# Spreading block 0's cache scores and values over the next head's projection, its choices over two heads, and reordering the expert dots

**Profile.** One profiled execution on the slowest core, in us unless ns is written; L12 is line 12 of the kernel. 1 busy time (PEld: TensorE's weight loads), 2 busy tenths in 40 slices (PEclk: granted clock), 3 DMA queues, 4 the chain that ended last, 5 costly groups with the idle time before them and its releaser, 6 DMA issues.

```text
span 2641.2 us, 29769 instructions
## 1 busy us (share of the span) xinstructions
PE 2378.9 (90%) x12218; PEld 1723.7 (65%) x12218; DVE 1584.8 (60%) x2490; ACT 503.8 (19%) x830; POOL 653.0 (25%) x464
## 2 busy tenths in 40 slices
PE   7988799988798927989999969999999999999993
PEld 6887559988795416888899969944444444444441
DVE  5545235588887588558925949145554555455558
ACT  5555221435353002101002314000000000000001
POOL 1000000121222254321200211033343434444331
PEclk9878799998899967999999989999999999999997
DMA  9666576686688798999999999999999999999995
GB/s 372 239 217 237 211 272 222 244 306 236 240 321 352 305 400 362 393 419 376 388 376 337 368 424 382 339 383 417 413 410 419 416 411 405 399 411 412 393 406 219
DMA packets 153159, 914.35 MB, mean 346 GB/s; under 512 B 15936, under 2 KB 18112, under 8 KB 53440
## 3 DMA queue, kind: packets, MB, share of 16 engines
q1 hardware_dynamic: 87456, 482.51, 47.6%
q0 software_dynamic: 56064, 404.78, 37.9%
q10 hardware_dynamic: 9504, 25.17, 2.4%
HBM read 886.18 MB, written 26.21 MB: 345 GB/s over the span
## 4 chain that ended last, share of the span: by engine, by line
PE 40%; DMA 34%; DVE 16%; ACT 4%; issue 3%; POOL 3%; SPq 0%; DVEq 0%; ACTq 0%; POOLq 0%
DMA scratch<-peer_v,idx_v 26%; PE bank L1620 14%; PE bank L1454 7%; DVE scratch L2051 5%; DMA cache<-u_tiles 4%; PE bank L1427 4%; PE bank L1603 3%; DVE arena_rounded L1693 3%; DMA arena<-peer_u,idx_u 2%; POOL arena L746 2%; DVE arena L1993 1%; PE bank L1309 1%; PE bank L1311 1%; PE bank L1310 1%; PE bank L1385 1%
## 5 line engine op out<-in xcount | busy, mean ns | idle before, releaser
L1993 DVE CUSTOM_DVE_ANT_0 arena<-arena,x 128x2048 f32<-128x2048 f32 x213 | 485.3, 2286 | 106.0 <-DMA arena<-peer_u,idx_u 105.4
L2051 DVE SCALAR_TENSOR_TENSOR scratch<-scratch,gate 128x2048 f32<-128x2048 f32 x112 | 263.3, 2351 | 375.5 <-DMA scratch<-peer_v,idx_v 375.4
L746 POOL DMA_INDIRECT arena<-peer_u,idx_u x213 | 314.1, 1475 | 622.9 <-DVE dots L1993 580.0
L761 POOL DMA_INDIRECT scratch<-peer_v,idx_v x112 | 226.0, 2018 | 464.5 <-DVE scratch L2051 455.8
L1620 PE MATMUL bank<-scratch,cache 128*128 128x128 f32 x2048 | 242.3, 279 | 28.7 <-DMA cache<-u_tiles 28.7
L1620 PEld LDWEIGHTS bank<-scratch,cache 128*128 128x128 f32 x2048 | 237.3, 195 | 31.0 <-DMA cache<-u_tiles 31.0
L1620 PE MATMUL bank<-scratch,ln_rows 128*128 128x128 f32 x2048 | 239.0, 277 | 14.0 <-DMA ln_rows<-u_tiles 12.2
L1620 PEld LDWEIGHTS bank<-scratch,ln_rows 128*128 128x128 f32 x2048 | 233.9, 193 | 16.3 <-DMA ln_rows<-u_tiles 14.3
L1643 PE MATMUL bank<-ln_rows,scratch 128*128 128x512 f32 x512 | 230.1, 592 | 0.7 <-ACT scratch L1111 0.7
L1643 PE MATMUL bank<-ln_rows,arena 128*128 128x512 f32 x512 | 230.0, 592 | 0.0
L1643 PE MATMUL bank<-cache,arena 128*128 128x512 f32 x512 | 230.0, 592 | 0.0
(11 more groups left out here) (256 smaller groups left out, 3605.0 us busy)
## 6 DMA issues: line engine op xcount, KB each, us to landing
arena<-w_heads SPq DMA_DIRECT2D x96, 1024.0 KB, 6.0
ln_rows<-u_tiles SPq DMA_DIRECT2D x64, 1024.0 KB, 8.1
cache<-u_tiles SPq DMA_DIRECT2D x64, 1024.0 KB, 7.9
ln_rows<-peer_v SPq DMA_DIRECT2D x64, 1024.0 KB, 9.7
cache<-peer_v SPq DMA_DIRECT2D x64, 1024.0 KB, 9.0
arena<-w_out SPq DMA_DIRECT2D x24, 1024.0 KB, 7.8
arena<-w_q SPq DMA_DIRECT2D x24, 1024.0 KB, 4.8
scratch<-w_out SPq DMA_DIRECT2D x8, 1024.0 KB, 9.6
```

The costliest lines, as they stand in the source:

```text
L746: pool.indirect_dma_start(out=u_row[slot], out_offset=None, in_=peer_u, in_offset=bass.IndirectOffsetOnAxis(ap=idx_u[:, p % 2, k:k + 1], a ...
L761: pool.indirect_dma_start(out=v_row[slot], out_offset=None, in_=peer_v, in_offset=bass.IndirectOffsetOnAxis(ap=idx_v[:, q % 2, k:k + 1], a ...
L1993: dve.tensor_tensor_reduce(u_row[slot], u_row[slot], x1[:, 0 if p < H else 2, :], 1.0, 0.0, ALU.mult, ALU.add, dots[:, p % 2, k:k + 1]).th ...
L2051: dve.scalar_tensor_tensor(out=residual2, in0=v_row[slot], scalar=coef[:, GROUPS_DENSE + q, k:k + 1], in1=residual2, op0=ALU.mult, op1=ALU ...
```

**Timings so far.**

| | before |
|---|---|
| time, median of 3 | 2641.68 us (2639.62 to 2644.88) |
| the profiled execution's own time | 2642.95 us |
| its span in the profile | 2641.2 us |
| TensorE busy | 2378.9 us (90%) |
| VectorE busy | 1584.8 us (60%) |
| ScalarE busy | 503.8 us (19%) |
| GpSimd busy | 653.0 us (25%) |
| DMA | 914.35 MB, mean 346 GB/s |
| chain of waits that ended last | PE 40%, DMA 34%, DVE 16%, ACT 4%, issue 3%, POOL 3% |

**Reference program.**

```python
h = x @ w_in                                  # q, k, v of both kinds of attention
o_diff = diff_attention(...)                  # softmax(q1 k1) - lam * softmax(q2 k2), block-causal
o_sb = stick_breaking_attention(...)          # suffix sums of softplus, strictly causal
x = layer_norm(ALPHA * x + concat(o_diff, o_sb) @ w_out)
# experts
s1, i1 = top_k(scores of 128 keys, 16); s2, i2 = top_k(the other 128 keys, 16)
top, pos = top_k(s1[:, None] + s2[None, :], 16);  eidx = 128 * i1 + i2;  g = softmax(top)
act = gelu(dot(x, peer_u[eidx])) * g
x = layer_norm(ALPHA * x + sum(act * peer_v[eidx]))
```

**Change tried.** For block 0, `turn` and `values0` of a head, which followed the next head's projection, now run among the units of the projection one head further on, and `stream_scores` and `past_scores` of the current head stand between its units too; ScalarE's and VectorE's orders and the loads follow. Two choices of block 0 (`choose(0, 2)` and `choose(0, 3)`), which stood behind a head, are interleaved with two heads each. The dots are placed anew: 36 instead of 48 beside the heads, up to 62 instead of 84 by the residuals, 104 instead of 128 before block 1's and 2's choices, 24 instead of 12 among the choices, and 168 instead of 180 before the pass over `peer_v`.

```diff
-TOGETHER = H * K + 52
+TOGETHER = H * K + 40
...
-DOTS_A_HEAD = 6
-DOTS_BESIDE_HEADS = H * DOTS_A_HEAD
-DOTS_TO_RESIDUALS = 84
-DOTS_WITH_CHOICE = 4
-
-CHOICES_AT = {1: 2, 3: 3}
-DOTS_BEFORE_HOT = H * K + 3 * DOTS_WITH_CHOICE
+DOTS_BY_HEAD = (6, 9, 12, 15, 18, 24, 30, 36)
+DOTS_BESIDE_HEADS = DOTS_BY_HEAD[-1]
+DOTS_TO_RESIDUALS = (44, 50, 56, 62)
+DOTS_TO_CHOICE = 104
+DOTS_WITH_CHOICE = 6
+
+CHOICE_HEADS = {2: 2, 4: 3}
+DOTS_BEFORE_HOT = DOTS_TO_CHOICE + 4 * DOTS_WITH_CHOICE
...
             def attend0(h):      # ScalarE
-                ahead = h + 1 < H
-
-                act.wait_ge(pastT_scored, h + 1)
-                act.activation(pastT, pastT_ps, ACT.Copy).then_inc(pastT_copied, 1)
-                exp_scores(0, h)
-                if ahead:
-                    round_w(h + 1, 6)
-                    round_w(h + 1, 7)
-                soften(0, h)
+                ahead, later = h + 1 < H, h + 2 < H
                 if ahead:
                     round_w(h + 1, 8)
                     round_w(h + 1, 9)
-                exp_sticks(0, h)
+
+                act.wait_ge(pastT_scored, h + 1)
+                act.activation(pastT, pastT_ps, ACT.Copy).then_inc(pastT_copied, 1)
                 if ahead:
                     round_w(h + 1, 10)
                     round_w(h + 1, 11)
+                if h > 0:
+                    copy_weights(0, h - 1)
+                exp_scores(0, h)
+                if h > 0:
+                    copy_outputs(0, h - 1)
+                soften(0, h)
...
-                copy_weights(0, h)
-                copy_outputs(0, h)
...
             for h in range(H - 1):      # TensorE
                 own_scores0(h)
-                for j in range(STREAMS):
-                    stream_scores(h, j)
-                project_rows(h + 1, {1: partial(past_scores, h)})
+                streams = [partial(stream_scores, h, j) for j in range(STREAMS)]
+                among = {0: streams[0:3], 1: streams[3:6], 2: streams[6:8], 4: [partial(past_scores, h)]}
+                if h > 0:
+                    among[3] = [partial(turn, 0, h - 1)]
+                    among[5] = [partial(values0, h - 1, 0)]
+                    among[6] = [partial(values0, h - 1, 1)]
+                project_rows(h + 1, among)
                 project_v0(h + 1)
                 turn_rows(h + 1)
-                turn(0, h)
-                for kind in range(2):
-                    values0(h, kind)
...
             def attend0(h):      # VectorE
-                ahead = h + 1 < H
+                ahead, later = h + 1 < H, h + 2 < H
+                if ahead:
+                    for u in range(8, UNITS):
+                        low_w(h + 1, u)
                 read_scores(0, h)
-                if ahead:
-                    low_w(h + 1, 6)
-                    low_w(h + 1, 7)
                 weigh_probs(0, h)
...
-            for h in range(H):
-                attend1(h)
-                if h in CHOICES_AT:
-                    choose(0, CHOICES_AT[h])
+            def attend_and_choose(h0, h1, j):
+
+                steps = chain(attend1(h0), attend1(h1))
+
+                def rows(every=False):
+                    for _ in range(2 * UNITS if every else 2):
+                        next(steps, None)
+
+                choose(0, j, rows)
+
+            def attend_alone(h):
+                for _ in attend1(h):
+                    pass
+
+            attend_alone(0)
+            attend_and_choose(1, 2, 2)
+            attend_and_choose(3, 4, 3)
+            for h in range(5, H):
+                attend_alone(h)
...
-            for n, upto in enumerate((56, 64, 72, 78)):
+            for n, upto in enumerate(DOTS_TO_RESIDUALS):
+                dots_upto(upto)
                 add_residual(1, n, out_banks(n), OUT_ORDER_1.index((n, 3)) + 1)
-                dots_upto(upto)
             ln1_moments(1)
-            dots_upto(81)
             ln1_shift(1)
-            dots_upto(DOTS_TO_RESIDUALS)
             ln1_affine(1, 0)
             ln1_affine(1, 1)
-            dots_upto(PLACES * K // 2)
-            choose(1, 0)
+            dots_upto(DOTS_TO_CHOICE)
+            for j in range(4):
+                dots_and_choice(DOTS_TO_CHOICE + (j + 1) * DOTS_WITH_CHOICE, 1, j)
             weigh(H - 1)
-            for j in range(1, 4):
-                dots_and_choice(H * K + j * DOTS_WITH_CHOICE, 1, j)
```

More of the change, by code:

```diff
@@ L18 @@
 from functools import partial
+from itertools import chain
 import concourse.bass as bass
@@ L112, in u_before, with picks_by_head @@
     return max((m for m in range(i) if u_slot(m) == u_slot(i)), default=None)
+def picks_by_head(h):
+    return range((DOTS_BY_HEAD[h - 2] if h > 1 else 0) // K, DOTS_BY_HEAD[h - 1] // K) if h > 0 else range(0)
 def group_at(p):
@@ L525, in _ @@
                 load_x(1, half)
-            for h in range(1, H):
-                load_past(h, (0, 1))
+            for h in range(H):
+                ahead = h + 2 < H
+                if ahead:
+                    load_rows(h + 2, 0)
                 if h + 1 < H:
-                    for j in range(4):
-                        load_rows(h + 1, j)
+                    load_past(h + 1, (0, 1))
+                if ahead:
+                    load_rows(h + 2, 1)
+                    load_rows(h + 2, 2)
+                if 0 < h < H - 1:
+                    load_past(h, (2, 3))
+                if ahead:
+                    load_rows(h + 2, 3)
                     for half in range(2):
-                        load_v(h + 1, half)
-                load_past(h, (2, 3))
+                        load_v(h + 2, half)
             def load_out(i):
@@ L554, in _ @@
                 load_out(i)
+            load_past(H - 1, (2, 3))
             for m in range(W_RING):
@@ L943, in attend0 @@
                     round_w(h + 1, 11)
+                if h > 0:
[4 more added lines that the diff above has]
+                soften(0, h)
+                if later:
+                    round_w(h + 2, 0)
+                    round_w(h + 2, 1)
+                exp_sticks(0, h)
+                if ahead:
                     copy_rows(h + 1)
+                if later:
+                    round_w(h + 2, 2)
+                    round_w(h + 2, 3)
+                if ahead:
                     copy_v0(h + 1)
                     copy_qk0(h + 1)
-                copy_weights(0, h)
-                copy_outputs(0, h)
-                if h + 2 < H:
-                    for u in range(6):
+                if later:
+                    for u in range(4, 8):
                         round_w(h + 2, u)
@@ L956, in attend1 @@
                 ahead = h + 1 < H
-                for p in range(PLACES):
-                    if (h - 1) * DOTS_A_HEAD < (p + 1) * K <= h * DOTS_A_HEAD:
-                        activate(p)
+                for p in picks_by_head(h):
+                    activate(p)
                 exp_scores(1, h)
@@ L1057, in _ @@
             act.activation(lam_exp[:, :], lam_dot[:, :], ACT.Exp).then_inc(act_init, 1)
-            for u in range(6):
+            for u in range(8):
                 round_w(1, u)
@@ L1061, in _ @@
                 attend0(h)
+            copy_weights(0, H - 1)
+            copy_outputs(0, H - 1)
             square(0)
@@ L1098, in _ @@
                 attend1(h)
-                if h in CHOICES_AT:
-                    gate_numerators(0, CHOICES_AT[h])
+                if h in CHOICE_HEADS:
+                    gate_numerators(0, CHOICE_HEADS[h])
             square(1)
@@ L1148, in ln2_scale @@
                        .then_inc(ln2_scaled, 1)
-            for p in range(2, DOTS_TO_RESIDUALS // K):
-                activate(p)
+            activate(1)
+            activate(2)
             ln1_deviation(1)
@@ L1163, in queries @@
                     copy_keys(1, j, i)
+            activate(3)
             queries(0)
+            activate(4)
             queries(1)
+            queries(2)
             activate(5)
-            queries(2)
             queries(3)
-            activate(6)
-            activate(7)
             dense = 0
             for j, upto in enumerate((3, 5, 7, HOT_AT[0] // A_CHUNK)):
+                if j in (1, 3):
+                    activate(6 + j // 2)
                 gate_numerators(1, j)
@@ L1236, in project_rows @@
                     mm.then_inc(w_used, 1)
-                    if u in between:
-                        between[u]()
+                    for step in between.get(u, ()):
+                        step()
             def project_v0(h):
@@ L1494, in _ @@
             streams = [partial(stream_scores, H - 1, j) for j in range(STREAMS)]
-            project_block0(0, {0: streams[0:3], 1: streams[3:6], 2: streams[6:8]})
+            project_block0(0, {0: streams[0:3], 1: streams[3:6], 2: streams[6:8], 3: [partial(turn, 0, H - 2)]})
             past_scores(H - 1)
-            project_block0(1)
+            project_block0(1, {0: [partial(values0, H - 2, 0)], 2: [partial(values0, H - 2, 1)]})
```

(74 more changed lines are left out.)

**Estimate beforehand.** It took VectorE as the bound beside the later heads, TensorE's projections as the next bound around the residuals, and DMA as nearly full for later gathers; -40 - 30 - 50 + 10 + 28 = -82 us gave 2560 us, range 2515 to 2612.

**Effect.** The edit saved 1.5% of the run time.

The changed kernel takes 2601.89 us (median of 4 runs, 2596.23 to 2603.09), beside 2640.65 us before in the same comparison: the ratio is 0.9848, with a 95% interval of 0.9828 to 0.9868, so 1.5% faster (39 us). The forecast was 2560 us, 82 us faster. The profiled execution took 2601.15 us, its span is 2599.4 us.

The account below looks back on a forecast made before the run.

Parts of the forecast that it names:

- Block 0: In block 0's heads: less TensorE idle time plus half of what full clock would give, 40 us gained in all.
- a higher clock: In block 0's heads: half of the 39 us that full clock would give TensorE over seven heads.
- the term for the gaps: In block 0: 3 us less TensorE idle time in each of seven heads, 20 us; the copying gap stays.
- Beside the later heads: Twelve dots leave (27 us of VectorE) and two choices have their waits filled with head work: 30 us gained.
- VectorE sets the pace: Beside the later heads: VectorE is the bound, TensorE idle for 18 of 80 us; part of the 30 us gain.
- Around the residuals: From first residual to affine step: 18 dots in place of 36, with VectorE busy 103 of 124 us; 50 us gained.
- TensorE's projections would take over as the bound: Around the residuals: with fewer dots there, TensorE's remaining projections become the bound; part of the 50 us gain.
- Later gathers: 12 more gathers at the choices cost 10 us, 12 more in the last stretch 28 us, at 2.6 us each.
- The rival to the other side: Block 0's queues stall, interleaving eats VectorE's savings, 24 later gathers cost 63 us against 50: 2655 us; chance of slower 0.08.

**Why the prediction was right in direction and wrong in size.**

The main cause of the measured gain is block 0's new order: with it alone the span fell by 28 us. With all the rest alone the kernel gained 18 us by its median (10 to 25 us by the interval), and 3 us by the span of its profiled execution, the slowest of seven. The dots' new places did gain 41 us around the residuals, but 35 us of that came back as 13.8 us in the pass over `peer_u` and 21.5 us behind the pass over `peer_v`. The main cause of the miss is the stretch beside the later heads, 8 us gained for 30 forecast.

- Block 0: 40 us were forecast, half from shorter gaps and half from a higher clock; 27 us were measured. So the term for the gaps failed. They hardly shrank: from 29.2 to 25.2 us over seven heads, where 3 us a head were forecast. The copy of a head's rows waits in ScalarE's queue behind the exponential of the head before, so the chain through scores and weights still reaches TensorE at each head's end (the chain of waits goes from VectorE's last step on the suffixes, at 100.99 us, to the copy at 101.77 us, and on to TensorE at 105.53 us). TensorE's busy time in these heads fell by 9 us, with the clock. The other 14 us came at a place that was not counted: from the copy of the last head's rows to the long run of the output projection it is 50.8 us in place of 64.8 us. There the values of the last two heads run at new places among the projection's first groups; TensorE's idle time fell by 6 us (13.5 to 7.7 us) and its busy time by 8 us (51.3 to 43.2 us), at a granted clock of 0.93 in place of 0.76. Both places together gave 10 us of idle time and 17 us of busy time.
- Beside the later heads: "VectorE sets the pace" was the step that failed. It was read from a window of 80 us with 18 us of TensorE's idle time, which held a choice; a head without one took 41.1 us, with VectorE busy for 33.7 us. With 48 dots cut to 64 of their 2048 columns, 85 us less work for VectorE, the stretch fell by only 7 us. So the 12 dots taken away brought no 27 us: in the changed kernel with its choices put back behind their heads, the four heads with three dots in place of six were 3.5 us shorter together. The interleaving of the choices was worth 13 us (324.2 us without it, 311.0 us with it). Against it, in the heads that keep six dots the change puts two instead of one ahead of the weighing of the probabilities. The second dot stands in the chain that feeds TensorE its next weights, and in the same kernel with its choices put back three such heads took 8.6 us more than before. The three parts, 3.5 and 13 us gained and 8.6 us lost, make up the 8 us. With the dots of each head placed later, and nothing else different from the change, the stretch took 296.9 us, 14 us less, and the kernel 2591.7 us, a ratio of 0.979 to the kernel before in place of 0.985.
- Around the residuals: 50 us forecast, 41 us measured. That fewer dots would shorten it was right: from the first residual add to the first affine step of the layer norm 18 dots stand for 36, and it takes 75 us for 116 us. Eight of the 18 only moved ahead of the first add, into a wait of 21 us for TensorE, and cost nothing there. What failed is that TensorE's projections would take over as the bound. TensorE is busy for 57 of the 75 us. VectorE is busy for 52 us and waits for the chosen rows of `peer_u` for most of the rest (22.7 us), with the DMA share at 1.01 and 422 GB/s: the gathers set the pace.
- Later gathers: 10 and 28 us were forecast, 13.8 and 21.5 us were measured. In the pass over `peer_u` TensorE's idle time before the tiles rose from 42.7 to 56.2 us, which is nearly the whole of it. The forecast reckoned with 12 more gathers there; 71 dots fall into the pass in place of 65. In the last pass TensorE takes 879.2 us whatever VectorE does, at 412 GB/s in place of 408, and the extra gathers show behind it: the tail is 62.5 us for 41.0 us. With 12 dots put back before that pass the tail was 35 to 42 us in three kernels, so the later gathers are its cause. The Trainium skill (Perfetto Trace Analysis, Roofline) bounds a single core at about 435 GB/s by its 16 DMA engines; the trace agrees as far as it goes, with 424 and 421 GB/s in the fullest slices before and after.
- The rival to the other side, that the three engines' queues would stall on each other in block 0 and leave no gain there, did not come true as such. The two stalls by order that were found, 2.3 to 3.8 us in each head with a second dot ahead and, with 12 dots put back before the choices, 37 us of TensorE's time behind ScalarE, are of that kind.

What stays open is what sets the clock of one head of block 0. The new order lowers TensorE's busy time over the seven heads: it is 227 to 240 us in the three kernels profiled with the old order and 215 to 221 us in the seven with the new one, block 0's order alone among them (219 us). But one head differs from the next in both: with the old order all heads but the first stood at 0.82 or 0.75, with the new one single heads stood anywhere from 0.71 to 0.95, and no run shows why.

**What to carry to other kernels.**

Read a repeating stretch by its period and not by a window of round numbers: a window that mixes plain rounds with a special one shows an average bound that neither has. Before filler work is credited with an engine's time, look whether it stands in the chain: 85 us less of it, in a stretch that did not wait for it, gained 7 us, while one 2.3 us piece ahead of the step that feeds another engine cost as much in every round that had it. Work moved out of a stretch has to be paid where it lands, and the end of a long pass that is full on TensorE and on DMA is a dear place.

**What the runs showed of the hardware that was not expected.**

The same instructions of a head took TensorE 28.4, 31.1 or 35.7 us, at mean granted clocks of 0.95, 0.85 and 0.74 (mixes of 2.4 and 1.2 GHz), in heads whose idle time is 3.6 to 3.7 us each; in the profiled execution of the kernel before all heads from the second on stood at 0.82. Two heads with the same work and the same idle time can thus be 7 us apart. And in the last pass, with the DMA share at 1.00 before and 1.01 after, 12 more gathers delayed no tile load that TensorE waited for: its 879.2 us stayed the same to a tenth, and the gathers showed only behind it.
